# Scores, probability transposes and value matmuls placed between the matmuls of the next 512-column group, in a two-layer hybrid decoder on eight cores

### What is the reference?

```python
D_MODEL, BATCH, SEQ, DEPTH, N_META, BLOCK = 1024, 16, 2048, 2, 16, 128
ATT_HEADS, ATT_KV_HEADS, ATT_HEAD_DIM = 8, 2, 64

def sliding_window_attention(q, k, v, sinks, rel_bias, valid):
    # q: (B, Lp, 8, 64); k, v: (B, Lp, 2, 64); a block of 128 queries sees its own and the previous block
    ...
    s = jnp.einsum('bnqhgd,bnkhd->bnhgqk', qb, kb).astype(jnp.float32) * (ATT_HEAD_DIM ** -0.5) + bias
    s = jnp.where(mask[None, :, None, None], s, NEG_INF)
    m = jnp.maximum(jnp.max(s, axis=-1, keepdims=True), sink)
    p = jnp.exp(s - m)
    denom = jnp.sum(p, axis=-1, keepdims=True) + jnp.exp(sink - m)
    p = (p / denom).astype(v.dtype)
    o = jnp.einsum('bnhgqk,bnkhd->bnqhgd', p, vb)
    return o.reshape(B, Lp, ATT_WIDTH)

def hybrid_layer(x, ...):
    h = rms_norm(x, g_pre)
    proj = h @ w_in                                    # (B, Lp, 8448)
    ...                                                # attention, retention, short convolution
    branch_out = jnp.einsum('blgc,gcd->blgd', branches, w_branch)
    gates = jax.nn.sigmoid(merge.reshape(B, Lp, N_BRANCH, D_MODEL))
    mixed = jnp.sum(gates * branch_out, axis=2) @ w_out
    return x + rms_norm(mixed, g_post)
```

### What does the change do?

The `S`, `PT` and `PV` jobs keep their places in the list, their waits and their number of matmuls. If such a job of a real chunk is followed on TensorE by a 512-column group (`pj`, `prv`, `br`, `o`) of a real chunk, and what that group needs (its inputs and its bank) is planned ahead of the job, the job only waits where it stood, and its matmuls are issued between those of the group (`takes`, `rides`, `ride`). A `PT` or `PV` job puts one of its matmuls behind each of the group's first six and two behind the seventh, or two behind each matmul of a `br` group. An `S` job puts one pair of score matmuls behind the group's second matmul and one behind its fifth (the first and the third in a `br` group). All other `S`, `PT` and `PV` jobs are issued as before (`alone`). The last small matmul signals as before, now from inside the group.

```diff
--- before.py
+++ after.py
@@ -660,6 +660,29 @@
     yb_of = Slots(order, place, 3, {"Ybe": lambda c, a: (
         [] if c.meta else [ends(c, "rO", a + 1) if a + 1 < c.nb else ends(reals[c.r + 1], "rO", 0)])})
 
+
+
+    takes = {}
+    from_g = {0: "yag", 1: "yrg", 2: "cvf"}
+    wait_of = {"pj": "hTe", "prv": "hTe", "o": "ms2", "br": None}
+    last = None
+    for kind, c, a in order:
+        if kind in wait_of and not c.meta and last is not None:
+            x = place[(last[0], last[1].i, last[2])]
+            end = bank.of[(kind, c.i, a, 0)][1]
+            if kind == "br":
+                need = (from_g[a[1]], c.i, 3)
+            else:
+                need = (wait_of[kind], c.i, 7 if kind == "o" else 3)
+            if place[need] < x and (end is None or place[end] < x):
+                takes[(kind, c.i, a)] = last
+        if kind in ("S", "PT", "PV"):
+            last = (kind, c, a) if not c.meta else None
+        elif kind in ("bT", "nT", "pj", "pv", "prv", "yaT", "rkT", "kv", "rS", "rO", "yrT", "br", "o"):
+            last = None
+    rides = {(k, c.i, a) for k, c, a in takes.values()}
+
+
     es = ExitStack()
     with es:
         def sb(shape, dt, name):
@@ -852,6 +875,66 @@
         def tensor_program(e):
             pe = Turn(e)
             pe.wait_ge(d_ident, 16)
+
+            def scores(c, a, m):
+
+                b, g = a
+                r = c.T
+                k0, nk, _, _ = k_blocks(c, b)
+                kk = kTm if c.meta else kT[c.r % 2]
+                cc, hh = m // 2, m % 2
+                p0 = hh * 64
+                bk = bank.of[("S", c.i, a, hh)][0]
+                return e.matmul(ps[bk][0:r, cc * 256:cc * 256 + nk],
+                                lhsT=buf(c, "qT")[p0:p0 + 64, 2 * g + cc, b * 128:b * 128 + r],
+                                rhs=kk[p0:p0 + 64, k0:k0 + nk], start=True, stop=True)
+
+            def turn_p(c, a, m):
+
+                r = c.T
+                _, _, kbs, _ = k_blocks(c, a[0])
+                j, i = m // len(kbs), m % len(kbs)
+                o, n, _, _ = kbs[i]
+                p = pp[p_of.of[("ex", c.i, a, 0)][0]]
+                q = 2 * j + i
+                return e.transpose(out=ps[bank.of[("PT", c.i, a, 0)][0]].bitcast(BF16)[0:n, q * 128:q * 128 + r],
+                                   in_=p[0:r, j, o:o + n], identity=ident[0:r, 0:r])
+
+            def values(c, a, m):
+
+                r = c.T
+                _, _, kbs, _ = k_blocks(c, a[0])
+                j, i = m // len(kbs), m % len(kbs)
+                o, n, vt, vs = kbs[i]
+                t = pT[pt_of.of[("pte", c.i, a, 0)][0]]
+                return e.matmul(ps[bank.of[("PV", c.i, a, 0)][0]][0:r, j * 65:(j + 1) * 65], lhsT=t[0:n, 2 * j + i, 0:r],
+                                rhs=vt[0:n, vs, j // 2, :], start=(i == 0), stop=(i == len(kbs) - 1))
+
+            def ride(job, k, n):
+
+                kind, c, a = job
+                if kind == "S":
+                    if k in (n // 8, n // 2):
+                        m = 0 if k == n // 8 else 2
+                        scores(c, a, m)
+                        ins = scores(c, a, m + 1)
+                        if m:
+                            ins.then_inc(done["S"], 1)
+                    return
+                one = turn_p if kind == "PT" else values
+                each = (2 * k, 2 * k + 2) if n == 4 else (k, k + 1) if k < 6 else (6, 8) if k == 6 else (8, 8)
+                for m in range(*each):
+                    ins = one(c, a, m)
+                    if m == 7:
+                        ins.then_inc(done[kind], 1)
+
+            def alone(kind, c, a):
+
+                one = {"S": scores, "PT": turn_p, "PV": values}[kind]
+                for m in range(4 if kind == "S" else 4 * len(k_blocks(c, a[0])[2])):
+                    ins = one(c, a, m)
+                ins.then_inc(done[kind], 1)
+
             for kind, c, a in order:
                 if kind == "bT":
                     slot = bank.of[(kind, -1, a, 0)]
@@ -888,6 +971,8 @@
                     for k in range(8):
                         ins = e.matmul(ps[slot[0]][:, 0:c.W], lhsT=w[:, k, col:col + 128], rhs=x[:, k, 0:c.W],
                                        start=(k == 0), stop=(k == 7))
+                        if (kind, c.i, a) in takes:
+                            ride(takes[(kind, c.i, a)], k, 8)
                     ins.then_inc(done["pj"], 1)
                 elif kind == "pv":
                     slot = bank.of[(kind, c.i, a, 0)]
@@ -913,13 +998,11 @@
                     for k in range(8):
                         ins = e.matmul(ps[slot[0]][0:r, :], lhsT=x[:, k, a * 128:a * 128 + r], rhs=w[:, k, :],
                                        start=(k == 0), stop=(k == 7))
+                        if (kind, c.i, a) in takes:
+                            ride(takes[(kind, c.i, a)], k, 8)
                     ins.then_inc(done["prv"], 1)
                 elif kind == "S":
                     b, g = a
-                    r = c.T
-                    k0, nk, _, _ = k_blocks(c, b)
-                    kk = kTm if c.meta else kT[c.r % 2]
-                    q = buf(c, "qT")
                     sc = [bank.of[(kind, c.i, a, x)] for x in range(2)]
                     pe.wait_ge(*at("qe", c, 2 * g + 1))
                     pe.wait_ge(*at("ke", c))
@@ -927,44 +1010,21 @@
                         pe.wait_ge(*at("car", c))
                     pe.wait_ge(*gone(sc[0]))
                     pe.wait_ge(*gone(sc[1]))
-                    for cc in range(2):
-                        for hh in range(2):
-                            p0 = hh * 64
-                            ins = e.matmul(ps[sc[hh][0]][0:r, cc * 256:cc * 256 + nk],
-                                           lhsT=q[p0:p0 + 64, 2 * g + cc, b * 128:b * 128 + r],
-                                           rhs=kk[p0:p0 + 64, k0:k0 + nk], start=True, stop=True)
-                    ins.then_inc(done["S"], 1)
+                    if (kind, c.i, a) not in rides:
+                        alone(kind, c, a)
                 elif kind == "PT":
-                    b, g = a
-                    r = c.T
-                    _, _, kbs, _ = k_blocks(c, b)
-                    slot = bank.of[(kind, c.i, a, 0)]
-                    p = pp[p_of.of[("ex", c.i, a, 0)][0]]
-                    v = ps[slot[0]].bitcast(BF16)
                     pe.wait_ge(*at("ex", c, a))
-                    pe.wait_ge(*gone(slot))
-                    for j in range(4):
-                        for i, (o, n, _, _) in enumerate(kbs):
-                            q = 2 * j + i
-                            ins = e.transpose(out=v[0:n, q * 128:q * 128 + r], in_=p[0:r, j, o:o + n],
-                                              identity=ident[0:r, 0:r])
-                    ins.then_inc(done["PT"], 1)
+                    pe.wait_ge(*gone(bank.of[(kind, c.i, a, 0)]))
+                    if (kind, c.i, a) not in rides:
+                        alone(kind, c, a)
                 elif kind == "PV":
-                    b, g = a
-                    r = c.T
-                    _, _, kbs, _ = k_blocks(c, b)
-                    slot = bank.of[(kind, c.i, a, 0)]
-                    t = pT[pt_of.of[("pte", c.i, a, 0)][0]]
                     pe.wait_ge(*at("pte", c, a))
                     pe.wait_ge(*at("ve", c))
                     if not c.meta:
                         pe.wait_ge(*at("car", c))
-                    pe.wait_ge(*gone(slot))
-                    for j in range(4):
-                        for i, (o, n, vt, vs) in enumerate(kbs):
-                            ins = e.matmul(ps[slot[0]][0:r, j * 65:(j + 1) * 65], lhsT=t[0:n, 2 * j + i, 0:r],
-                                           rhs=vt[0:n, vs, j // 2, :], start=(i == 0), stop=(i == len(kbs) - 1))
-                    ins.then_inc(done["PV"], 1)
+                    pe.wait_ge(*gone(bank.of[(kind, c.i, a, 0)]))
+                    if (kind, c.i, a) not in rides:
+                        alone(kind, c, a)
                 elif kind == "yaT":
                     r = c.T
                     slot = bank.of[(kind, c.i, a, 0)]
@@ -1058,6 +1118,8 @@
                     for k in range(4):
                         ins = e.matmul(ps[slot[0]][:, 0:c.W], lhsT=w[:, 4 * g + k, :], rhs=x[:, k, 0:c.W],
                                        start=(k == 0), stop=(k == 3))
+                        if (kind, c.i, a) in takes:
+                            ride(takes[(kind, c.i, a)], k, 4)
                     ins.then_inc(done["br"], 1)
                 elif kind == "o":
                     b, h = a
```

### What did one profiled run look like?

The page is one execution under the profiler, slowest core; times in us unless marked ns, Lnnn a source line. Parts: engine busy times, 40 slices in busy tenths (PEclk is TensorE's granted clock), DMA queues, the critical chain, the costliest instruction groups (busy, mean ns, idle before and its releaser), DMA issues.

```text
span 2799.3 us, 56812 instructions; the slowest of 8 cores (2780.3 to 2799.3 us)
## 1 busy us (share of the span) xinstructions
PE 2732.4 (98%) x17036; PEld 1353.2 (48%) x17036; DVE 1902.4 (68%) x5043; ACT 1184.8 (42%) x2358; POOL 912.4 (33%) x821
## 2 busy tenths in 40 slices
PE   5999999999999999999999999999999999999996
PEld 2445545455454544544445454544545455454542
DVE  4756858577585857858577586766857677585753
ACT  2434535344453534445244452534435344443422
POOL 1013342433234243332433234332332433224243
PEclk9789999999999999999999999999999999999998
DMA  9969867867689776864555545565544655554452
GB/s 199 233 153 228 234 180 199 225 191 203 197 211 220 199 211 199 199 199 160 175 173 184 179 164 173 180 199 169 186 159 167 198 172 181 181 180 161 142 197 97
DMA packets 129729, 521.82 MB, mean 186 GB/s; under 512 B 15552, under 2 KB 16584, under 8 KB 122120
## 3 DMA queue, kind: packets, MB, share of 16 engines
q1 hardware_dynamic: 121240, 472.49, 52.1%
q0 software_dynamic: 8192, 45.68, 10.9%
HBM read 507.62 MB, written 78.72 MB: 209 GB/s over the span
## 4 chain that ended last, share of the span: by engine, by line
PE 93%; DVE 3%; DMA 2%; issue 1%; POOL 1%; SPq 0%; DVEq 0%; POOLq 0%; ACT 0%; ACTq 0%
PE ps L889 59%; PE ps L1059 12%; PE ps L1072 8%; PE ps L914 4%; PE ps L949 2%; PE ps L933 1%; PE ps L965 1%; DMA wr<-w_packed 1%; PE ps L871 1%; PE ps L902 1%; PE ps L1000 1%; PE ps L1028 1%; PE ps L976 1%; PE ps L1010 1%; PE ps L987 1%
## 5 line engine op out<-in xcount | busy, mean ns | idle before, releaser
L889 PE MATMUL ps<-hT,wr 128*128 128x512 bf16 x7808 | 1799.4, 383 | 5.0 <-DVE f L1325 1.4
L889 PEld LDWEIGHTS ps<-hT,wr 128*128 128x128 bf16 x7808 | 744.7, 98 | 851.3 <-issue 64.8
L1165 ACT ACTIVATE k<-ps 128x512 bf16<-128x512 f32 x384 | 228.7, 596 | 638.9 <-PE ps L889 631.3
L1740 POOL TENSOR_TENSOR x<-f,x 128x512 f32<-128x512 f32 (+1 forms) x130 | 183.0, 1422 | 598.7 <-DVE f L1614 598.7
L1588 DVE SCALAR_TENSOR_TENSOR f<-k,ps 128x512 f32<-128x512 bf16 x384 | 255.2, 684 | 161.7 <-PE ps L1059 158.1
L1720 POOL TENSOR_TENSOR f<-f 128x512 f32<-128x512 f32 (+1 forms) x136 | 164.9, 1213 | 503.2 <-DVE f L1588 502.6
L1446 DVE CUSTOM_DVE_ANT_0 f<-ps,bias,nsink 128x256 f32<-128x256 f32 (+2 forms) x520 | 214.6, 468 | 141.2 <-PE ps L933 139.2
L1177 ACT ACTIVATE p<-f,ast 128x256 bf16<-128x256 f32 (+2 forms) x520 | 216.3, 488 | 54.1 <-DVE ast L1446 54.1
L1072 PE MATMUL ps<-wr,mx 128*128 128x512 bf16 x1024 | 230.4, 381 | 3.3 <-POOL mx L1730 3.3
L1730 POOL TENSOR_TENSOR mx<-f 128x512 bf16<-128x512 f32 x128 | 171.7, 1342 | 80.1 <-DVE f L1588 69.8
L1152 ACT ACTIVATE f<-ps 128x512 f32<-128x512 f32 (+1 forms) x204 | 116.0, 571 | 148.4 <-PE ps L889 146.2
(11 more groups left out here) (174 smaller groups left out, 3222.3 us busy)
## 6 DMA issues: line engine op xcount, KB each, us to landing
wr<-w_bf SPq DMA_DIRECT2D x285, 512.0 KB, 4.5
wr<-w_bf SPq DMA_DIRECT2D x120, 768.0 KB, 4.9
wr<-w_bf SPq DMA_DIRECT2D x45, 1024.0 KB, 4.9
wr<-w_bf SPq DMA_DIRECT2D x120, 384.0 KB, 4.4
x<-x SPq DMA_DIRECT2D x64, 512.0 KB, 7.2
x<-xs SPq DMA_DIRECT2D x64, 512.0 KB, 6.9
xs<-x SPq DMA_DIRECT2D x32, 512.0 KB, 7.0
out<-x SPq DMA_DIRECT2D x32, 512.0 KB, 5.2
```

Of the source, the lines that this page charges most:

```text
L889: ins = e.matmul(ps[slot[0]][:, 0:c.W], lhsT=w[:, k, col:col + 128], rhs=x[:, k, 0:c.W], start=(k == 0), stop=(k == 7))
L1165: e.activation(out=k[:, 0:c.W], in_=ps[slot[0]][:, 0:c.W], func=AF.Tanh, scale=0.5).then_inc(done["tme"], 1)
L1740: e.tensor_tensor(out=x[0:r, hs], in0=z[0:r, :], in1=x[0:r, hs], op=ALU.add).then_inc(done["za"], 1)
```

### What were the times without the change?

| | before |
|---|---|
| median of 3 runs | 2897.29 us (2804.26 to 3049.46) |
| the profiled execution's own time | 2800.8 us |
| span of the profiled core (core 7, the slowest) | 2799.3 us |
| spans of all cores | 2780.3 to 2799.3 us |
| TensorE matmuls (PE), busy | 2732.4 us, 98% |
| TensorE weight loads (PEld), busy | 1353.2 us, 48% |
| VectorE (DVE), busy | 1902.4 us, 68% |
| ScalarE (ACT), busy | 1184.8 us, 42% |
| GpSimd (POOL), busy | 912.4 us, 33% |
| chain of work that ended last | PE 93%, DVE 3%, DMA 2%, issue 1%, POOL 1% |
| score matmuls (L933) | x512, median record 279 ns |
| transposes of the softmax's output (L949) | x1032, median record 219 ns |
| value matmuls (L965) | x1024, median record 193 ns |
| mean granted TensorE clock, core 7 | 0.982 |

### What did the forecast say?

The prediction took TensorE to bound the kernel. To 2801 us it added 21 us for second shape switches of score jobs and 8 us for bare weight loads, giving 2830 us, with a range of 2785 to 2910 us.

### Did it help?

New time over old: 1.0048, so close to no change.

The changed kernel takes 2816.16 us against 2803.36 us for the kernel before (medians of 20 runs each); the ratio is 1.0048, with a 95% interval of 1.0026 to 1.0069. It is slower by half a per cent, 13 us. The ratio leaves out executions in which a die ran clearly slower, and the others lie in two groups (in the changed kernel with a granted clock of 0.99 or 0.98 on the slowest core): 2785.9 to 2789.8 and 2800.4 to 2804.3 us before, 2803.3 to 2805.6 and 2815.6 to 2818.9 us after, so that group against group the change costs 17 and 14 us.

The account below looks back on a forecast made before the run.

Parts of the forecast that it names:

- That TensorE bounds, and that only what it pays for the order counts: TensorE busy 1248.49 of 1250 us where the change acts; other engines have slack, so only the matmuls' order can matter.
- That transposes and value matmuls have nothing to gain: Transpose and value jobs on TensorE: weight loads already hidden; losing all cost over columns would return about 5 us.
- That entering and leaving the 64-row shape costs 0.19 us, and is paid twice: Score jobs on TensorE: 0.41 us each, 0.19 us of it for the shape switch, which splitting makes happen twice.
- Each of about 110 riding jobs, 21 us: Score jobs split inside long groups: 0.19 us more for each of about 110, adding 21 us.
- At 5 ns that is 8 us: Single short matmuls between long ones: weight load may lie bare at some 1,700 places, 5 ns each, adding 8 us.

### Why was the prediction right in its mechanism and wrong in its size?

The main cause of the measured loss of 13 us (ratio 1.0048, interval 1.0026 to 1.0069) is that TensorE changes between the 128-row and the 64-row shape 77 times more in each direction, since each riding score job (one whose matmuls stand between those of a 512-column group) is cut in two. A score job costs 0.42 us whole and 0.62 us in two halves. Kept whole in the middle of a long group, with transposes and value matmuls riding as well, it gave the time of the kernel before (ratio 1.0004, interval 0.9993 to 1.0015). Two terms of the prediction's sum failed: the number of score jobs that pay the second entry and exit, put at about 110 where 77 do, and 8 us for weight loads left bare, which the traces do not show at all.

- **That TensorE bounds, and that only what it pays for the order counts: right.** Over the same 13,580 matmuls of one core the changed kernel took 2217.0 us where the kernel before took 2205.5 us. These are the matmuls of a steady stretch with the TensorE clock practically full. VectorE and ScalarE waited longer ahead of their attention steps (46 and 96 us more in the page), and this did not reach TensorE: with the score jobs whole but signalled just as late, the stretch took 2206.2 us.
- **That transposes and value matmuls have nothing to gain: right.** The prediction saw 0.02 us in a transpose job over its columns. A transpose holds up the next matmul by 56 ns and a value matmul by 29 ns, in a row of their like as between long ones.
- **That entering and leaving the 64-row shape costs 0.19 us, and is paid twice: right.** Measured 0.20 us more for each split job (622 against 420 ns). With score matmuls over all 128 rows, split in the same places, the loss fell from 11.5 to 1.2 us.
- **"Each of about 110 riding jobs, 21 us": the count was wrong.** Only 77 of the 128 score jobs ride. In the trace of the kernel before 45 of the other 51 are followed on TensorE by another small job; for the few left, the group behind does not meet the rest of the condition. The number could have been counted in the plan of jobs; it was guessed. At 77 x 0.20 the term is 15.5 us.
- **"At 5 ns that is 8 us" for weight loads left bare in the alternation: nothing of this term was measured.** The number of places was right (92 transpose jobs and 118 value jobs ride, with eight matmuls each), the price was not. With score jobs alone again and the rest riding, the stretch came within 0.7 us of before. The small matmul starts 216 ns behind the long one, as another long one would, and the next long one 29 or 56 ns behind the small one: no weight load shows in between.
- **Not foreseen: 1 to 2 us came back.** 65 riding score jobs lie in the stretch, which at 0.20 us gives 13.1 us, and 11.2 to 12.0 us were measured on four cores. On core 7 the waits of TensorE of over 0.12 us in the stretch fell from 5.9 to 4.3 us in sum: where it was late anyway, it waited less for others. On core 1 late starts fell from 7.1 to 5.0 us, but 1.4 us of that is 3.4 us at the lower clock which only the kernel before had there. That the waits shrank because of the later arrival is inferred from the sums and was not tested.

So the forecast of 29 us over the profiled 2801 us was about twice the measured 13 us: 5.5 us too much by the count, 8 us by a price that isn't there and 1 to 2 us for the waits. What is left over, about 1 us, is less than the interval of the ratio allows for. The time of 2816 us lay within the stated range of 2785 to 2910 us, which was wide enough to hold a gain as well as a loss, so that says little for the forecast of 2830 us.

The Trainium skill, "TensorEngine Tiling (Array Packing)", section Key Properties, says that changing the tiling mode drains TensorE, while changing only the tile does not. The traces agree in when the price falls due: 96 ns on the way from 128 to 64 rows and about as much on the way out. They do not show that it is a drain: the weight load, which takes 92 to 97 ns, starts late in the same places.

In the traces the two score matmuls of a pair start 3 to 4 ns apart, and the next pair starts 0.12 us behind the first, for 256 columns. The Trainium skill, "TensorE: Matmul & The Clock Gate", Part 3, sections The mechanism and Measured speedup vs the span model, has matmuls on different row groups start about 4 ns apart and run side by side. The traces agree.

### What carries over to other kernels?

In this kernel short matmuls of the full row shape could stand anywhere between long ones on a busy TensorE: their price was that of their columns (56 ns for 128, 29 ns for 65), and moving them neither gained nor lost. Matmuls of another row shape should be kept together, so that the entry and the exit are paid once; cut in two a job of four cost 0.20 us more here, and one by one 0.80 us more (51.9 us over 65 jobs), where they also lost the partner that ran beside them. Before a price per job is multiplied, count from the plan how many jobs meet the condition.

### What did the runs show of the hardware?

The price of a change of shape is not special to 64 rows. In the kernel before, core 1, the attention's first block of a sequence takes 16 keys from the meta tokens and 128 from its own block; its eight value matmuls alternate between 16 and 128 rows, and its eight transposes between 16 and 128 columns. Start us, us (a row joins the matmuls of a job and shows the shape of the first):

```profile
711.25 1.14 PE L965 MATMUL ps<-Vx,pT 16*128 16x65 bf16 x8
712.23 1.89 PE L889 MATMUL ps<-hT,wr 128*128 128x512 bf16 x8
714.05 1.33 PE L949 MATMUL ps<-ident,p 128*16 128x128 bf16 x8
715.22 1.03 PE L1059 MATMUL ps<-cga,wr 128*128 128x512 bf16 x4
...
726.88 0.41 PE L965 MATMUL ps<-Vx,pT 128*128 128x65 bf16 x8
727.13 1.89 PE L889 MATMUL ps<-hT,wr 128*128 128x512 bf16 x8
```

The value job takes 712.23 - 711.25 = 0.98 us, against 727.13 - 726.88 = 0.25 us for eight matmuls that all have 128 rows: about 0.1 us for each of its seven changes. The transposes take 1.17 us, where a job of one shape takes 0.45 us. That is about 0.1 us for each of their seven changes too. The same 0.1 us appears for 64 rows, 16 rows and 16 columns; padding the 16 meta keys to 128 was not tried.
